# A hybrid block kernel: the second weight chunk ahead of the tokens and tables, the third projection tile ahead of the row of norms

**Profiler page.** The page is one execution under the profiler, slowest core; times in us unless marked ns, Lnnn a source line. Parts: engine busy times, 40 slices in busy tenths (PEclk is TensorE's granted clock), DMA queues, the critical chain, the costliest instruction groups (busy, mean ns, idle before and its releaser), DMA issues.

```text
span 2228.2 us, 22501 instructions
## 1 busy us (share of the span) xinstructions
PE 2058.6 (92%) x9234; PEld 1255.8 (56%) x9234; DVE 688.2 (31%) x1003; ACT 536.8 (24%) x822; POOL 110.7 (5%) x119
## 2 busy tenths in 40 slices
PE   6999999898989897989898889888998999999998
PEld 4766553333333332333332468787877788887886
DVE  4634230010101010101010364732476643435324
ACT  5224230000001000000010353232343342324225
POOL 3430000000000000000000000132000000000000
PEclk9999999999999999999999999999999999999999
DMA  9420648999999999999999622110113222223331
GB/s 237 136 83 1 239 168 344 428 429 427 429 429 429 428 428 428 428 428 428 429 428 428 258 103 77 57 39 20 57 57 106 103 76 85 104 78 120 114 133 57
DMA packets 47285, 516.51 MB, mean 232 GB/s; under 512 B 5728, under 2 KB 5856, under 8 KB 11632
## 3 DMA queue, kind: packets, MB, share of 16 engines
q1 hardware_dynamic: 44640, 508.39, 56.1%
q0 software_dynamic: 2576, 7.14, 1.4%
HBM read 509.18 MB, written 6.29 MB: 231 GB/s over the span
## 4 chain that ended last, share of the span: by engine, by line
PE 71%; DMA 21%; DVE 4%; ACT 3%; issue 1%; SPq 0%; POOL 0%; DVEq 0%; ACTq 0%
DMA arena<-in_w_gu_dram 20%; PE bank L2211 11%; PE bank L2233 5%; PE bank L861 4%; PE bank L860 4%; PE bank L862 4%; PE bank L537 3%; PE bank L538 3%; PE bank L539 3%; PE bank L2034 3%; PE bank L2168 2%; PE bank L892 2%; PE bank L894 2%; PE bank L893 2%; PE bank L2196 2%; PE bank L1902 2%
## 5 line engine op out<-in xcount | busy, mean ns | idle before, releaser
L2211 PE MATMUL bank<-arena 128*64 128x512 f32 x2048 | 480.9, 626 | 85.0 <-DMA arena<-in_w_gu_dram 84.1
L2211 PEld LDWEIGHTS bank<-arena 128*64 128x64 f32 x2048 | 162.4, 144 | 373.6 <-issue 372.5
L2614 DVE TENSOR_TENSOR arena<-arena,bank 128x256 f32<-128x256 f32 x64 | 26.9, 421 | 691.0 <-ACT arena L2825 691.0
L2233 PE MATMUL bank<-arena 128*64 128x512 f32 x1024 | 232.3, 594 | 0.7 <-ACT arena L2829 0.6
L2825 ACT ACTIVATE arena<-bank 128x256 f32<-128x256 f32 x64 | 24.6, 384 | 564.5 <-PE bank L2211 564.5
L2233 PEld LDWEIGHTS bank<-arena 128*64 128x64 f32 x1024 | 76.5, 137 | 141.0 <-issue 141.0
L861 PE MATMUL bank<-input_rest,weight_rounded 128*128 128x512 f32 x352 | 140.3, 399 | 0.0
L860 PE MATMUL bank<-input_rounded,weight_rest 128*128 128x512 f32 x352 | 140.2, 398 | 0.0
L862 PE MATMUL bank<-input_rounded,weight_rounded 128*128 128x512 f32 x352 | 138.2, 392 | 0.0
L537 PE MATMUL bank<-input_rounded,weight_rest 128*128 128x512 f32 x312 | 130.7, 419 | 4.2 <-DVE weight_rest L949 4.2
L538 PE MATMUL bank<-mix_rest,unit_rounded 128*128 128x512 f32 x312 | 126.7, 406 | 0.0
(11 more groups left out here) (477 smaller groups left out, 2901.4 us busy)
## 6 DMA issues: line engine op xcount, KB each, us to landing
arena<-in_w_gu_dram SPq DMA_DIRECT2D x128, 2048.0 KB, 28.5
arena<-in_w_d_dram SPq DMA_DIRECT2D x64, 2048.0 KB, 25.0
arena<-in_wpack_dram SPq DMA_DIRECT2D x83, 1024.0 KB, 4.9
arena<-in_x_dram SPq DMA_DIRECT2D x2, 2048.0 KB, 8.9
arena<-in_xT_dram SPq DMA_DIRECT2D x2, 1024.0 KB, 7.0
ple_kept<-arena SPq DMA_DIRECT2D x8, 256.0 KB, 2.0
x_kept<-arena SPq DMA_DIRECT2D x4, 512.0 KB, 2.6
arena<-x_kept SPq DMA_DIRECT2D x1, 2048.0 KB, 8.1
```

The costliest lines, as they stand in the source:

```text
L2211: last = mm(ab[64 * x:64 * x + 64, :], xsT[:, k, 64 * x:64 * x + 64], w[x][:, k, :], start=k == 0, stop=k == KD - 1)
L2233: last = mm(bank[4 + n][64 * x:64 * x + 64, :], hidT[c % 2][:, P * t + 64 * x:P * t + 64 * x + 64], w[:, x, t, 512 * n:512 * n + 512], sta ...
```

**Timings so far.**

| | us |
|---|---|
| median of 3 runs | 2230.49 |
| lowest, highest | 2230.1, 2235.13 |
| the profiled execution, timed | 2229.99 |
| its span in the trace | 2228.2 |
| TensorE busy (matmul) | 2058.6 (92%) |
| VectorE busy | 688.2 (31%) |
| ScalarE busy | 536.8 (24%) |
| GpSimd busy | 110.7 (5%) |
| mean granted TensorE clock | 0.973 |

**Reference program.**

```python
def rms_norm(x, g):
    y = xf * lax.rsqrt(jnp.mean(xf * xf, axis=-1, keepdims=True) + EPS)
    return (y * g.astype(F32)).astype(x.dtype)

def first_block(x, norm1_g, w_in, ...):
    h = rms_norm(x, norm1_g[i])
    proj = h @ w_in[i]
    hy_in, q, k, v, pool_in = jnp.split(proj, cuts, axis=-1)
    filt = hyena_filter(L, hy_f_w1[i], ...)    # sin(freq * (z @ w1 + b1)), a second such layer, w_out, decay
    y_hy = hyena_mixer(hy_in, ..., filt, hy_skip[i])    # begins with a short convolution of three taps
    y_na = neighbourhood_attention(q, k, v, na_rpb[i])
    y_pool = pool_mixer(pool_in, ...)
    ...
    x = x + expert_choice_moe(rms_norm(x, norm2_g[i]), ...)
```

**Modification.** On SyncE's queue chunk 1 is issued before `xtok0` and the constants, and chunks 2 and 3 wait until chunk 1 has landed. GpSimd's loads (the filter network's inputs first, then the other tables) wait for chunk 1 too, and no longer for the transposed x alone. On TensorE tile 2 stands ahead of the row of norms, and tile 3 between that row and the filter network's first layer. On ScalarE the rounding of chunk 2 moves ahead of the first two tiles' output, and the four exponentials of the decay behind it.

```diff
--- before.py
+++ after.py
@@ -1700,9 +1700,10 @@
             sp.dma_start(xT[:, 2048:4096], A["xT"][:, 2048:4096]).then_inc(S("xT_in1"), 16)
             sp.dma_start(first_half(slot(0), 1), first_half(wpack[0], 1)).then_inc(S("chunk_in0"), 16)
             sp.wait_ge(S("xT_in1"), 16)
+            chunk(1)
             sp.dma_start(xtok0, A["x"].rearrange("(i p) d -> p i d", p=P)).then_inc(S("xtok_in"), 16)
-            chunk(1)
             sp.dma_start(view(8192, 3 * P + P), A["consts"]).then_inc(S("consts_in"), 16)
+            sp.wait_ge(S("chunk_in1"), 16)
             chunk(2)
             chunk(3)
             for c in range(4, C_OUT1):
@@ -1790,7 +1791,7 @@
         @block.gpsimd
         def _(pool):
             own = Own(pool, "pool_own")
-            pool.wait_ge(S("xT_in1"), 16)
+            pool.wait_ge(S("chunk_in1"), 16)
             pool.dma_start(pos, A["pos"]).then_inc(S("fnet_in"), 16)
             pool.dma_start(fw1, A["fw1"]).then_inc(S("fnet_in"), 16)
             pool.dma_start(fw2, A["fw2"]).then_inc(S("fnet_in"), 16)
@@ -1902,16 +1903,17 @@
                     last = mm(b, wl[:, k, m], hhi[k], start=False, stop=k == KD - 1)
                 last.then_inc(S("proj_filled"), 1)
 
-            proj(0)
-            proj(1)
+            for u in range(3):
+                proj(u)
             pe.wait_ge(S("consts_in"), 16)
             pe.wait_ge(S("r1_made"), 1)
             for i in range(NT):
                 last = mm(bank[0][:, P * i:P * i + P], r1[:, i:i + 1].to_broadcast([P, P]), ident, start=True, stop=True)
             last.then_inc(S("sq1_summed"), 1)
+            proj(3)
             pe.wait_ge(S("fnet_in"), 16 * 5)
             mm(bank[1][:, :], fw1, pos, start=True, stop=True).then_inc(S("net1_filled"), 1)
-            for u in range(2, 6):
+            for u in range(4, 6):
                 proj(u)
             pe.wait_ge(S("fh_made"), nth("fh_made", 1))
             mm(bank[1][:, :], fw2, fh, start=True, stop=True).then_inc(S("net2_filled"), 1)
@@ -2679,9 +2681,6 @@
                 fn(xjunk, xtok0[:, i, :], ACT.Square, accum_out=r1[:, i:i + 1]).then_inc(S("xsq_made"), 1)
             act.wait_ge(S("var1_made"), nth("var1_made", 1))
             fn(r1, r1, ACT.Sqrt).then_inc(S("sd1_made"), 1)
-            act.wait_ge(S("fnet_in"), 16 * 5)
-            for i in (3, 2, 1, 0):
-                fn(decay[:, i, :], decay[:, 0, :], ACT.Exp, scale=col("negt", i)).then_inc(S("decay_made"), 1)
 
             def proj_out(u):
                 act.wait_ge(S("proj_scaled"), nth("proj_scaled", u + 1))
@@ -2692,9 +2691,12 @@
                 first_rounded(c, 0)
                 first_rounded(c, 1)
 
+            next_rounded(2)
             proj_out(0)
             proj_out(1)
-            next_rounded(2)
+            act.wait_ge(S("fnet_in"), 16 * 5)
+            for i in (3, 2, 1, 0):
+                fn(decay[:, i, :], decay[:, 0, :], ACT.Exp, scale=col("negt", i)).then_inc(S("decay_made"), 1)
             act.wait_ge(S("angle_made"), 1)
             fn(fh, fa, ACT.Sin).then_inc(S("fh_made"), 1)
             proj_out(2)
```

**Forecast.** TensorE, starved between tiles 1 and 3, was taken to bound the first 60 us: 8.5 idle plus 0.6 slower matmuls less 0.5 wait gives 8.6; the sum used was 2230.5 - 8.5 = 2222, predicted 2222.0 us, range 2218.5 to 2227.5.

**Outcome.** Run time stayed within half a per cent, down by 0.46%.

| | before | after |
|---|---|---|
| median, us | 2231.94 (5 runs) | 2221.50 (5 runs) |
| lowest, highest | 2230.1, 2235.13 | 2220.14, 2222.86 |
| span of the profiled execution | 2228.2 | 2220.1 |
| mean granted TensorE clock | 0.973 | 0.973 |

The ratio is 0.9954, 95% interval 0.9943 to 0.9966: 0.46% faster, 10.3 us, between 7.6 and 12.7. The median of the kernel before is over five runs here; over the first three of them it was 2230.49.

A forecast was written before the change was run, and what follows sets the result against it.

The forecast's parts named there:

- the carrying through: After the gap: all later work, the expert weights' stream included, starts from TensorE's progress and moves with it; 8.5 us.
- starved stretch: TensorE between tiles 1 and 3: tile 1 ends at 26.29, the norms' row starts at 34.75 after 8.47 us idle.
- its own terms: At TensorE's gap: 8.5 us idle, plus 0.6 of slower matmuls, less about 0.5 for a short wait: 8.6 us.
- chunk 1 early: Weight chunk 1, moved ahead of 2 MB, lands near 16 and is rounded by 21, well before 26.3.
- tile 2 at once: On TensorE, tile 2 follows tile 1 directly and fills about 5.6 us, ending at 31.9.
- the limit: VectorE's chain moves only about 3.5 us earlier, TensorE 9; they meet near 52, with a wait up to 1 us.
- when the tokens land: The tokens' load behind chunk 1 lands later, near 24 or 25; norms follow 6.55 us later, at 31 to 31.5.
- the crowded DMA engines: Tokens, tables, chunks 2 and 3 crowd the DMA; a late chunk keeps TensorE waiting: 2238 us; slower had chance 0.06.
- land about 5 later: GpSimd's tables, held behind chunk 1, arrive about 5 us later, which nobody was expected to notice.
- what the clock cost: On TensorE after the gap, eight matmuls take 2.60 us instead of 2.03 at the slower clock; priced at 0.6.
- It is the loads: New loads, old engine order: norms near 27, first turn of the values near 136.7, about 2224 us; no chance given.
- it is the order on TensorE and ScalarE: New engine order, old loads: tile 2 fills the gap, first turn of the values near 137.6, about 2225; no chance given.

**Why the prediction was right, and where its steps missed.**

**The main cause.** TensorE had stood still for 8.47 us before the row of norms (the small matmuls that spread the tokens' norms over all partitions), and with the change it stands still for none of it. The norms were ready at 26.98 us instead of 34.61, and a whole projection tile stood ahead of the row. The lead is measured at the first turn of the values, the first transposition on TensorE behind the last projection tile, which began at 144.52 us before and at 135.10 after. From the two timelines and chains of waits the sum is: 8.47 of idle time, plus 1.75 because the row and the network's first layer take 0.89 and 0.86 us of the chain at the full clock instead of 2.05 and 1.45 after the gap, less 0.79 because tile 1 ended at 27.08 instead of 26.29. That makes 9.43; the traces show 9.42. Later work keeps the lead but for 1.7 us in the profiled execution. The median fell from 2231.94 to 2221.50.

**Right: the place, the size and the carrying through.** The forecast was that the first 60 us are bound by TensorE's starved stretch, that about 8.5 us of it would go, and that all later work, the expert weights' stream included, would move with it: 2222.0. The time was 2221.50, but that the two are 0.5 us apart is partly luck. The forecast took 8.5 us (its own terms add up to 8.6) from a median of 2230.49 over three runs; over five runs the median before was 2231.94, 1.5 us more, and the gain was 10.4 us, 1.9 more, and the two errors nearly cancelled. The lead was 9.42 us at 135 us and 7.74 at the first expert product; the difference is one stretch of slower clock (below), not a new wait. In the expert stage TensorE waited 82.9 us for expert weights against 84.1 before.

**Right: chunk 1 early, tile 2 at once, and the limit.** The second weight chunk was expected to land near 16, and its rounding began at 15.44; the third tile followed the second without an idle time. VectorE's chain, which scales each finished tile by the norms, empties its bank and makes the rest of the next chunk, was expected to move only 3.5 us earlier and to meet TensorE near 52, with a wait of up to 1 us. It moved 3.2 us, the rest of chunk 3 at 52.12 instead of 55.35, and TensorE did not wait. It did not move by the 7.6 us that the norms came earlier, because the row of norms, at 32.51, stands behind the third tile.

**Missed: when the tokens land.** I took the tokens' own transfer time and the megabyte put ahead of it, and got 24 to 25 us, norms at 31 to 31.5 and a wait of 0.5 us. They landed at 20.5, norms were ready at 26.98, and nothing waited. The step that failed was to count the holding back of GpSimd's loads only as a delay of those loads that nobody would notice, and not as engine time given back to the large loads; the crowded DMA engines came up only as a way to a slower kernel. With those loads held back and nothing else changed, the tokens took 7.6 us instead of 10.1, chunk 1 could be rounded at 20.8 instead of 26.3, and the kernel took 2223.56 us (0.9972 of before). With chunk 1 ahead of the tokens but GpSimd's loads not held back, the tokens took 16.6 us, and the kernel took as long as before (ratio 1.0, interval 0.999 to 1.0009). So the reordering of the two large loads, on which the prediction rested, is worth nothing by itself; the line about GpSimd is what makes it work. On top of that line the reordering is worth 2.8 us more at the first turn of the values (136.35 against 139.18, with the old order of the engines).

**Half right: the tables "land about 5 later".** GpSimd's first nine loads were issued 4.6 us later and landed 4.1 to 8.0 us later by their times from issue to landing, and nobody waited. The sixteen loads of the bias tables behind them were issued 4.6 us later too (20.81 against 16.23), but GpSimd could begin to add the mask to them at 62.50 instead of 67.95, 5.4 us earlier. With the same loads and the old order of the engines it began at 67.58, so what the runs show is that the holding back did the bias tables no harm.

**Mis-sized: what the clock cost.** I priced it at 0.6, reading a block of eight matmuls that took 2.60 instead of 2.03. After the change the block behind the network's first layer takes 2.43 at the full clock too, so that reading was mostly the change from one kind of matmul to another. What the clock cost stood in the row of norms (2.05 against 1.05 us busy) and in the filter network's first layer (1.66 against 1.02), 1.75 us on the chain. While the row ran, from 34.75 to 36.80, the granted clock was 0.50, the level of 1.2 GHz; after the change it was 1.00, 2.4 GHz, throughout 30 to 40 us. The Trainium skill, "TensorE: Matmul & The Clock Gate", section "What's actually happening", says that the array runs at 1.2 or 2.4 GHz by how busy it has been; the trace agrees: the row, made of the same matmuls, took about twice as long after 8.47 us of idle time as with none before it. With only GpSimd's loads held back the row came after 2.11 us of idle time and took 1.53 us; with only the large loads reordered it came after 7.91 and took 2.05. Against the 8.6 us of the forecast's terms the lead at the first turn of the values had 1.15 more from the clock, 0.5 more from a wait that never came and 0.79 less from tile 1's later end: 9.46 by this sum, 9.42 in the traces.

**The rivals.** "It is the loads" and "it is the order on TensorE and ScalarE" are both true by themselves: the new loads with the old order of the engines gave 0.9953 (2220.72 us), the new order with the old loads 0.9969 (2224.32 us). At the first turn of the values they gain 8.17 and 6.69 us, and together 9.42, not 14.9, since both remove the same gap: one makes the norms early, the other gives TensorE a tile to do until they come. The engines' order on top of the new loads is worth 1.25 us at that point, which the times don't resolve. One rival was not tried: in the kernel before the tokens were in at 20.9 us, but ScalarE began their squares at 28.20, since its order puts the rounding of chunk 1 first. Squares ahead of that rounding might have made the norms early with no load moved; no run shows it.

**Why GpSimd's loads weigh so much.** Shown: from the issue of the two large loads until chunk 1 was in, the kernel before took 15.4 us, in which SyncE's queue moved 3.46 MB and GpSimd's 1.60 MB. With only GpSimd's loads held back it took 9.7 us, with 3.55 MB of SyncE's and none of GpSimd's. So most of the 5.7 us are plain bytes: I estimate 4.4 us for the 1.60 MB at the 366 GB/s of the 9.7 us. The rest is a lower rate in all, 329 GB/s against 366. In the kernel before GpSimd's loads had 45% of the engines' time from 15 to 20 us and 38% from 20 to 25. The Trainium skill, "DMA: Bandwidth & Descriptors", section "Queues, rings and completion order", says that each DMA engine takes turns between the queues that have work for it, a packet at a time. That fits: a large load was slowed by GpSimd's queue though it had been issued first. No run here shows the turns themselves, and none separates GpSimd's first loads from its bias tables. A second thing stays open: from 30 to 35 us of the kernel before, with the bias tables under way, the DMA share was 1.04 and the rate only 187 GB/s, and it was SyncE's queue that had 87% of the engines' time, for 0.76 MB.

**What to carry to other kernels.**

When a small gap waits for a load, look at what else the DMA engines do in that stretch, in bytes and engine share by queue, before reordering the large loads; holding back small tables that nobody needs yet was here one line, and with it alone the first turn of the values came 5.3 us sooner and the kernel took 0.9972 of its time. Price an early load together with the one that it is put ahead of: with the large loads reordered and nothing else changed, the second weight chunk came 10.9 us earlier for nothing, because the tokens took 16.6 us instead of 10.1. And if one part closes a gap by earlier data and another by other work in it, don't add their gains; try each alone.

**What the runs showed of the hardware that was not expected.**

- The granted clock fell in one execution and not in another for the same work after the same waits. From 197 to 202 us of the kernel after it was 0.66 on average, and 0.50 (1.2 GHz) from 197 to 200, and four groups of matmuls took 5.24 us; the kernel before ran the same groups in 3.54, at 1.00, after the same busy time in the 12 us ahead of them (10.49 us of TensorE in both). With the new loads and the old order of the engines they took 3.55 us by the chain, with GpSimd's loads held back alone 1.6 more. A difference of 1 to 2 us between single profiled executions can be that alone, which is why the first turn of the values, at 135 to 145 us, is the better measure of this change.
- The second product of tile 0 (eight matmuls, rounded weight by rest of the input) took from 2.53 to 3.62 us over the seven profiled executions, with the same granted clock of 1.00 and no idle time: 2.53 before, 3.62 with the change and with only GpSimd's loads held back, 3.26, 3.18, 2.75 and 2.66 in the others. With the change it took 1.09 us longer and had started 0.33 us earlier, which is nearly all of the 0.79 us that tile 1 ended later. The three kernels in which GpSimd's loads were held back have the three longest times (3.26, 3.62, 3.62) and the highest DMA rates from 15.97 to 19.5 us (420, 417 and 431 GB/s, against 381 to 402 in the others). Whether the one makes the other was not tried.
